# Stick-breaking mask: a VectorE add in PSUM in place of a TensorE product of the identity with the mask table

## The diff under test

In the arg step the two products of the identity with the table T_NSTRICT (one for each diagonal block) are gone; the suffix-sum product now ends the accumulation there. VectorE waits for the filled bank, adds the same table to the diagonal blocks (one instruction over 128 partitions x 256) in PSUM and signals a new semaphore `masked`; ScalarE's exponential waits for it instead of for TensorE. In VectorE's program the add of head i-2 stands behind the z step of head i-1.

```diff
+        masked = sem("masked")
...
                     elif kind == "arg":
-                        wait_filled(act, l, step)
+                        act.wait_ge(masked, l * SB_HEADS + h + 1)
                         act.activation(sba[:, h, :], bank(step)[:, 0:TRI], ACT.Exp).then_inc(act_drained, 1)
...
                             if kind == "arg":
-                                mm(o, tab[:, T_SUM:T_SUM + P], sba[:, h, at:at + P], start=False, stop=False)
-                                if i == j:
-                                    last = mm(o, ident, tab[:, T_NSTRICT:T_NSTRICT + P], start=False, stop=True)
-                                else:
+                                last = mm(o, tab[:, T_SUM:T_SUM + P], sba[:, h, at:at + P], start=False, stop=(i == j))
+                                if i != j:
                                     last = mm(o, tab[:, T_NONE:T_NONE + P], sba[:, h, SEQ:TRI], start=False, stop=True)
...
+                    elif kind == "arg":
+
+                        wait_filled(dve, l, step)
+                        diag = bank(step)[:, 0:TRI].rearrange("p (b j) -> p b j", b=3)[:, 0:3:2, :]
+                        dve.tensor_tensor(diag, diag,
+                                          tab[:, T_NSTRICT:T_NSTRICT + P].unsqueeze(1).broadcast_to([P, 2, P]),
+                                          ALU.add).then_inc(masked, 1)
```

## The program it belongs to

```python
strict = key_pos[None, :] < t[:, None]
z = jnp.einsum('bqhd,bkhd->bhqk', qblk, kf) * scale
log_rem = jnp.where(strict, jax.nn.log_sigmoid(-z), 0.0)
after = lax.cumsum(log_rem, axis=3, reverse=True) - log_rem
a = jnp.where(strict, jnp.exp(jax.nn.log_sigmoid(z) + after), 0.0)
return jnp.einsum('bhqk,bkhd->bqhd', a, vf)
```

## Baseline

| | |
|---|---|
| median of 3 runs | 2050.55 us (2048.3 to 2053.36) |
| the profiled execution | 2049.23 us, span 2046.9 us |
| TensorE matmul busy | 1842.6 us (90%) |
| VectorE busy | 493.1 us (24%) |
| ScalarE busy | 308.7 us (15%) |
| DMA moved | 555.09 MB, mean 271 GB/s |

### Profiler output for the unedited kernel

How to read it: one execution, slowest core, us unless ns; L and a number is a source line. 1 busy time by engine, 2 the same in 40 slices (tenths; PEclk the granted TensorE clock), 3 DMA queues, 4 the chain that set the end, 5 groups by cost and what they waited for, 6 DMA issues and landing times.

```text
span 2046.9 us, 19747 instructions
## 1 busy us (share of the span) xinstructions
PE 1842.6 (90%) x7080; PEld 847.7 (41%) x7081; DVE 493.1 (24%) x939; ACT 308.7 (15%) x601; POOL 112.0 (5%) x63
## 2 busy tenths in 40 slices
PE   7999999999889888888699999999998888888875
PEld 3545564544433233332254555544444332333221
DVE  0141100311541312222401411003126312221216
ACT  2111250100202121100111113301001110211101
POOL 3000003000110000000030000030003000000000
PEclk9999999999899999999999999999998999999998
DMA  9433333355589999999944333233556899999995
GB/s 343 183 131 118 123 117 128 124 187 227 208 353 421 422 421 421 421 422 421 403 157 155 132 123 124 103 135 112 213 223 235 363 421 421 420 422 421 421 422 230
DMA packets 78028, 555.09 MB, mean 271 GB/s; under 512 B 9536, under 2 KB 9920, under 8 KB 11488
## 3 DMA queue, kind: packets, MB, share of 16 engines
q1 hardware_dynamic: 74880, 542.28, 66.6%
q10 hardware_dynamic: 2560, 7.77, 1.0%
q0 software_dynamic: 480, 3.63, 0.4%
HBM read 551.55 MB, written 2.10 MB: 270 GB/s over the span
## 4 chain that ended last, share of the span: by engine, by line
issue 91%; POOL 5%; PE 2%; DVE 1%; DMA 1%; POOLq 0%; SPq 0%; DVEq 0%
POOL xs L654 2%; POOL xs L653 2%; PE pp L923 1%; DMA ring<-in_w_in 1%; POOL proj L676 0%; POOL yT L672 0%; PE pb L911 0%; POOL yT L674 0%; POOL yT L673 0%; DVE xs L1339 0%; DVE xs L1725 0%; DVE xs L1723 0%; POOL rstd L686 0%; SPq L546 0%; POOLq L647 0%
## 5 line engine op out<-in xcount | busy, mean ns | idle before, releaser
L923 PE MATMUL pp<-ring,xT 128*128 128x512 f32 (+1 forms) x1536 | 657.0, 584 | 7.6 <-DMA ring<-in_w_in 7.0
L923 PEld LDWEIGHTS pp<-ring,xT 128*128 128x128 f32 x1536 | 289.5, 192 | 328.6 <-issue 308.3
L1175 PE MATMUL pp<-ring,xT 128*64 128x512 f32 x1424 | 373.1, 598 | 49.5 <-DMA ring<-in_w_up 37.3
L1175 PEld LDWEIGHTS pp<-ring,xT 128*64 128x64 f32 x1424 | 119.6, 137 | 245.5 <-issue 229.4
L1221 PE MATMUL pb<-ring,ra 128*64 128x512 f32 x752 | 189.1, 601 | 31.6 <-issue 8.9
L936 PE MATMUL pp<-ring,yT 128*128 128x512 f32 x384 | 167.3, 598 | 9.3 <-ACT yT L791 6.7
L1175 PE MATMUL pp<-proj,xT 128*64 128x512 f32 x368 | 120.0, 607 | 10.7 <-DMA kvup<-in_w_up 9.1
L1221 PEld LDWEIGHTS pb<-ring,ra 128*64 128x64 f32 x752 | 60.3, 138 | 147.0 <-issue 124.7
L936 PEld LDWEIGHTS pp<-ring,yT 128*128 128x128 f32 x384 | 73.4, 192 | 100.8 <-issue 97.7
L844 ACT ACTIVATE sba<-pb 32x512 f32<-32x512 f32 x64 | 37.4, 585 | 505.3 <-PE pb L1221 505.3
L1632 DVE COPY sba<-pb 32x512 f32<-32x512 f32 x64 | 44.1, 688 | 220.5 <-PE pb L1221 220.5
(11 more groups left out here) (236 smaller groups left out, 1411.5 us busy)
## 6 DMA issues: line engine op xcount, KB each, us to landing
ring<-in_w_down SPq DMA_DIRECT2D x94, 1024.0 KB, 21.7
ring<-in_w_gate SPq DMA_DIRECT2D x90, 1024.0 KB, 20.7
ring<-in_w_in SPq DMA_DIRECT2D x88, 1024.0 KB, 4.8
ring<-in_w_up SPq DMA_DIRECT2D x88, 1024.0 KB, 19.2
ring<-in_w_o SPq DMA_DIRECT2D x32, 1024.0 KB, 4.8
proj<-in_w_up SPq DMA_DIRECT2D x24, 1024.0 KB, 19.1
proj<-in_w_down SPq DMA_DIRECT2D x24, 1024.0 KB, 21.1
proj<-in_w_gate SPq DMA_DIRECT2D x22, 1024.0 KB, 20.8
```

The costliest lines, as they stand in the source:

```text
L923: last = mm(pp[2 * (c % 2) + t][:, 0:w], xT[:, k, t * P:(t + 1) * P], w_slice(u, kk, w), start=(k == 0), stop=(k == KT - 1))
L1175: last = mm(bank[rows, :], x[:, k, rows], w_slice(u + side, kk), start=(k == 0), stop=(k == KT - 1))
```

## A guess before measuring

The prediction took TensorE to bound the changed stretch and DMA the expert stage. Removing 24 products at 0.22 us, with VectorE's add free, gave 2050.55 - 5.3 = 2045.3 us, range 2041 to 2050.

## On the chip

The kernel needs nearly the same time, 0.39% less.

The kernel after took 2041.36 us (median of 7 runs, 2040.24 to 2041.98), the kernel before 2048.51 us on the same chips. The ratio is 0.9961 with a 95% interval of 0.9948 to 0.9974: some 8 us or 0.39% faster, with 5 to 11 us inside the interval (the means of the runs are 8.0 us apart, the medians 7.2 us). The profiled execution took 2041.98 us, with a span of 2039.4 us.

A forecast was written before the change was run, and what follows sets the result against it.

The forecast's parts named there:

- What bounds the stretch: Input projection and stick-breaking heads, 245 to 275 us: TensorE busy all 30.00 us, VectorE 3.37 us, DMA engines 0.30.
- The price of a product: Stick-breaking heads: 24 mask products removed in two layers, 0.22 us of TensorE time each, 5.3 us, all on the path.
- It reaches the end through the DMA-bound expert stage: Expert stage, DMA share 1.01: TensorE's progress releases its loads, so the 5.3 us gain should reach the kernel's end.
- the forecast of a start 2.7 us earlier: Expert stage of each layer: the DMA-saturated stretch should start about 2.7 us earlier and keep its length.
- VectorE's add is free: Stick-breaking heads: 12 x 0.4 = 5 us of new VectorE work should cost nothing.
- The slack: Stick-breaking heads: some 2.4 us remain between the exponential's end near 261.15 and TensorE's return to the banks at 263.58.
- the 0.28 us forecast: Stick-breaking heads: ScalarE's exponential, starting at 260.37 us before, would start near 260.65 behind VectorE's add.
- The sum, 2045.3 us and most likely within 0.3%: Whole kernel: 2050.55 - 5.3 = 2045.3 us, a gain of 0.26%; chance of staying within 0.3% 0.65.

The follow-up runs named there:

- the enlarged term: The kernel before with each mask product made three times, 48 products more in two layers: 2057.99 us, ratio 1.0046 (1.0029 to 1.0062).

## Looking back

### Why the prediction was right about the products and fell short of the result

The main cause has two parts, both on TensorE. The 24 products of the identity with the mask table cost 0.22 us each and were on the path: with the code length held at that of before, the kernel without them was 0.25% faster, 5.1 us (2.5 to 7.6). The other part is their instructions: TensorE's loop became 48 instructions shorter. The queue that brings instructions moves them in blocks of 256, and at the end of a layer TensorE jumps over a never-taken branch (for overflowing experts) out of block 29 and then back to the loop's head. The jump back was instruction 7949, in block 31, which starts at 7936 and had to be fetched first; it is now instruction 7901, in block 30. With the code shortened by 48 instructions that are never executed, and all products left in, the kernel before fell from 2048.43 to 2042.81 us; with 48 such instructions added, the kernel after rose from 2041.36 to 2044.78 us. The second part is 2.8 us by means where the products are gone, and 6.8 us where they are in. So 5.1 and 2.8 us make the measured 8 us, but only because both are counted from the same run between them; the two parts measured apart, 5.1 and 6.8 us, would make 12 us.

- **What bounds the stretch** (TensorE, busy throughout): right. It took 0.44 us less from group to group of steps, 9.54 for 9.98 us.
- **The price of a product** (24 x 0.22 = 5.3 us, by the distance between starts and not by the 0.39 us of the records): right. Two products more for each one cost 0.20 us a piece, ratio 1.0046 (1.0029 to 1.0062), and 5.39 us for 24 of them in the trace, 0.22 us each.
- **It reaches the end through the DMA-bound expert stage**: right, by the enlarged term: 9.4 of 10.7 us arrived (5.9 to 12.7 by the interval). That the full stage starts earlier and keeps its length holds in layer 1, where it took 520.94 us before and 521.32 us after from the last output-projection chunk to its end, and started 1.46 us earlier when counted from the layer's head. In layer 0 the forecast of a start 2.7 us earlier can't be seen in the two traces: the chunk came 0.61 us later, as two drops of the clock had taken about 3.2 us.
- **VectorE's add is free**: right. Added alone it gave a ratio of 1.0005 (0.999 to 1.0021), TensorE met no wait in those steps, and from the first stick-breaking transposes to the retention output products of layer 1 it took 153.06 us for 153.04 us. With the add left out of the kernel after, that stretch of layer 0 took 150.40 us for 150.41 us. The slack was there; the delay of the exponential was 0.11 us and not the 0.28 us forecast.
- **The sum, 2045.3 us and most likely within 0.3%**: this failed. The step that failed is that the sum held nothing but the time of the removed products; it had no term for the place of the code. In place of nothing, the longer code's effect measured 3 to 7 us of kernel time and 4.65 us of TensorE's pause. The measured ratio of 0.9961 is beyond 0.3% (its interval reaches 0.9974), and the median of 2041.36 us only just inside the range from 2041 us. Of the 3.9 us between 2045.3 and 2041.36 us, 2.0 us are the base: the sum started from the median of three runs of before, 2050.55 us, where seven gave 2048.51 us. The missing term was to be seen in the kernel before: TensorE's pause of 12.1 us at the head of layer 1 ended without a releaser in the profile ("issue") and not with VectorE's data, which had been there 5.7 us earlier. Of that 1.0 us is left in the kernel after.

The Trainium skill, page "Runtime: NRT & Kernel Launch", section "Instruction fetch mechanics", says that instructions come in blocks of 16 KiB (256 instructions), fetched in sequence, and that a taken branch to a block that isn't held has to wait for its fetch. This case's traces agree: 16.4 KB a packet, a pause of 12.1 to 12.8 us in all four traces with the jump back in block 31 (the kernel before, the same with each mask product made three times, with VectorE's add in addition, and the kernel after with the never-taken branch lengthened), and of 7.2 to 7.5 us in the three with it in block 30 (the kernel after, twice, and the kernel before with that branch shortened).

The traces of before and after differ by more than this term in the middle, and those differences are not the change's: in layer 0 the kernel after lost about 1.7 and 1.5 us behind two waits of TensorE to drops of the clock that the trace of before doesn't have, and before's expert stage was 2.35 us longer (523.60 for 521.25 us), with a drop near 995 us that the trace of after doesn't have; that the drop caused it is not shown. A second trace of the kernel after lacked one of the two drops. Such differences between single traces are well within the scatter of 9 us that the runs of before have.

What stays open: the effect of the code's place is 5.6 us by medians (6.8 by means) with the mask products in and 3.4 us (2.8 by means) with them gone, while the pause differs by about as much in both cases, 4.95 and 5.3 us. By the scatter of the single runs the means' difference of 4.0 us has a standard error of 1.1 us, so it is hardly chance, and its cause was not looked for. It may lie in the clock drops: 11 of 29 executions of before fell in a group at 2051.0 to 2054.4 us, and none of the kernel with the shortened branch went over 2045.1 us. The interval between the first fetch and the next, 5.3 us, of which the first packet itself took 1.0 us, is read from the packets' times; what fills the rest was not tested apart from the pause.

### What to carry to other kernels

When a change shortens or lengthens the code of an engine with a long unrolled loop, look at how that engine's first instruction of the next pass is released in the trace: "issue" after a long pause, with the data ready earlier, can be a price of code placement: here TensorE was 5.7 us late, and 48 instructions fewer took 4.65 us of it away. The instruction queue's packets show it: 64 for 62. To measure a small change apart from it, hold the code length with instructions in a branch that is never taken. The add on VectorE cost nothing measurable, as the bank was handed back 2.2 us before TensorE returned; such slack can be read from the timeline.

### What the runs showed of the hardware

- Instructions that are never executed changed the time by 0.30% (ratio 0.997, 0.9958 to 0.9981), with the pause of TensorE at a jump 4.95 us shorter when the place where the jump over the branch lands, and the jump back behind it, lay in block 30 and not 31. The first block was fetched while the DMA engines were full (share 1.01 from 1014 to 1019 us in before), the next two, 5.3 us later, when they no longer were (0.39 from 1020 to 1025 us).
- Only one packet came in the last 17 us of TensorE's work ahead of the jump (at 996.8 us before, 1005.3 us after), and in the kernel before the next one, which fits block 31, came 2.4 us after that work had ended. So block 31 was not held when TensorE jumped out of block 29. The lead of that one packet varied: 6.4 us in the kernel after, 14.6 us in the same kernel with the lengthened branch, though block 29 begins 69 instructions ahead of the jump in both.
- The granted clock behind a wait of 2.4 us fell in one execution and not in another of the same program (0.83 and 1.00 over 10 us), from 2.4 towards 1.2 GHz. Of 29 runs of before, the 11 fastest (2045.0 to 2046.3 us) had a mean clock of 0.979 to 0.982 and the 11 slowest (2051.0 to 2054.4 us) one of 0.975 to 0.978, so single executions differ by more than this change is worth.
- VectorE's add on PSUM took 0.42 us for 128x256, as much as its multiply in SBUF of the same size.
